# Stacked 128-row operands for the recurrence of a hybrid transformer kernel, with the last solve result in two banks copied by two engines

## The diff under test

K and B of a chunk are laid side by side in one 128-column block, so that one matmul has both as its 128 output rows, and their transposes, and V with U, are stacked as 128-row operands. In `products` a pair has 8 matmuls in place of 12, and in `quads` 12 in place of 20. V is transposed twice, so a pair has five transposes, and the token copy is 640 columns wide. The unit-diagonal tile E1D has both chunks' halves (256 columns, not 128). The last round writes its result into two banks; ScalarE copies 64 rows of one and VectorE 64 rows of the other, and `quads` waits for both. VectorE's copies stand after its fixed other work of the group. The preparation steps 6 to 10 are put in another order and write by chunk.

```diff
...
-        TOK = [mix[:, b:b + 512].rearrange("p (a t) -> p a t", a=4) for b in pb]
+        TOK = [mix[:, b:b + 640] for b in pb]
+        KB = [[mix[:, b + 256 * ck:b + 256 * ck + 128] for ck in range(2)] for b in pb]
+        VU = [[mix[:, b + 384 + 128 * ck:b + 512 + 128 * ck] for ck in range(2)] for b in pb]
...
-        FAR, D1 = heads(1280), heads(1920)
-        E1D, D2T, D4I, W_, Y_ = heads(512), heads(640), heads(1920), heads(1536), heads(1664)
-        W1 = heads(640)
-        SQUARES = [mix[:, b + 640:b + 640 + 1536].rearrange("p (a s) -> p a s", a=2)[:, :, 0:128] for b in pb]
-        D2 = pure_and_unit(1408)
-        NV = [mix[:, b + 1280:b + 1664].rearrange("p (h s) -> p h s", h=2) for b in pb]
+        FAR, D1 = heads(1408), heads(2048)
+        D2T, D4I, W_, Y_ = heads(768), heads(2048), heads(1664), heads(1792)
+        E1D = [mix[:, b + 1792:b + 2048].rearrange("p (h c t) -> p h c t", h=2, c=2) for b in pb]
+        W1 = heads(768)
...
-        LP = [mix[:, b + 768:b + 1280].rearrange("p (h a t) -> p h a t", h=2, a=4) for b in pb]
-        UG = [mix[:, b + 1536:b + 1792].rearrange("p (h a t) -> p h a t", h=2, a=2) for b in pb]
-        Qt = [mix[:, b + 1792:b + 1920].rearrange("p (c t) -> p c t", c=2) for b in pb]
-        tA, tK, tB, tV = range(4)
-        KA, KR, BA, BR = range(4)
+        NT, N2T, N4I = pure_and_unit(1920), pure_and_unit(640), heads(2048)
+        LP = [mix[:, b + 896:b + 1408].rearrange("p (h c a t) -> p h c a t", h=2, c=2, a=2) for b in pb]
+        G_ = heads(128)
...
+        def g_and_u(p, ck):
+            at, step = pb[p] + 128, 256 + 128 * ck
+            return mix[rows_of[1 - ck], at:at + 2 * step].rearrange("p (a s) -> p a s", a=2)[:, :, 0:128].rearrange(
+                "p a (h t) -> p h a t", h=2)
...
+        keys_of = [rows_[:, 4:8, :].rearrange("p a t -> p (a t)") for rows_ in row_of]
+        new_keys, old_keys = [[v.rearrange("p (q c t) -> p q c t", c=4, t=CH)[:, :, cut, :] for v in keys_of]
+                              for cut in (slice(0, 4, 3), slice(1, 3))]
...
+        def keys_at(ht, d, t, ck):
+            at = 256 * (d * T // 128 + t) + 128 * ck
+            return keys_of[ht][:, at:at + 128]
+
+        def a_and_r(ht, d, t, ck, hs):
+            at, step = d * T + 128 * t + 64 * (1 - ck), 2 * T + 64 * (2 * ck - 1)
+            return row_of[ht].rearrange("p a t -> p (a t)")[hs, at:at + 2 * step].rearrange(
+                "p (a s) -> p a s", a=2)[:, :, 0:64]
...
-                        nc.gpsimd.tensor_tensor(E1D[p], LP[p][:, :, BA, :],
-                                                eye64[:, :].unsqueeze(1).to_broadcast([128, 2, 64]), ADD).then_inc(
-                                                    diag_sb(), 1)
+                        nc.gpsimd.tensor_tensor(E1D[p], LP[p][:, :, :, PA, :],
+                                                eye64[:, :].unsqueeze(1).unsqueeze(1).to_broadcast([128, 2, 2, 64]),
+                                                ADD).then_inc(diag_sb(), 1)
...
-                        tiles = [(hd, rows_of[hd], rows_of[ck], rows_of[1 - ck],
-                                  slice(128 * t + 64 * ck, 128 * t + 64 * ck + 64)) for ck in range(2) for hd in range(2)]
-                        for hd, hs, cs, os, c in tiles:
-                            mm(ps[2 * p + hd][cs, 128:256], H[hs, B_ + d, c], H[hs, d:d + 3:2, c], start=True, stop=True)
-                        for hd, hs, cs, os, c in tiles:
-                            mm(ps[2 * p + hd][cs, 256:320], H[hs, A_ + d, c], H[hs, B_ + d, c], start=True, stop=True)
-                        for hd, hs, cs, os, c in tiles:
-                            last = mm(ps[2 * p + hd][cs, 0:128], H[hs, K_ + d, c], H[hs, d:d + 3:2, c], start=True, stop=True)
+                        tiles = [(hd, rows_of[hd], ck, rows_of[1 - ck]) for ck in range(2) for hd in range(2)]
+                        for hd, hs, ck, os in tiles:
+                            mm(ps[2 * p + hd][:, 128 * ck:128 * ck + 128], keys_at(ht, d, t, ck)[hs, :],
+                               a_and_r(ht, d, t, ck, hs), start=True, stop=True)
+                        for hd, hs, ck, os in tiles:
+                            last = mm(ps[2 * p + hd][os, 256:320], a_and_r(ht, d, t, ck, hs)[:, 0, :],
+                                      keys_at(ht, d, t, ck)[hs, 64 * (1 - ck):64 * (2 - ck)], start=True, stop=True)
                         last.then_inc(prod_ps(), 1)
...
-                        tr(b0[:, 256:384], H[:, A_ + d, c], ident)
-                        tr(b0[:, 384:512], H[:, K_ + d, c], ident)
-                        tr(b1[:, 256:384], H[:, B_ + d, c], ident)
+                        tr(b0[:, 384:512], keys_at(ht, d, t, 0), ident)
+                        tr(b1[:, 0:128], row_of[ht][:, d, c], ident)
+                        tr(b1[:, 128:256], keys_at(ht, d, t, 1), ident)
+                        tr(b1[:, 256:384], ush[:, 4 + ht, c], ident)
                         tr(b1[:, 384:512], ush[:, 4 + ht, c], ident).then_inc(tok_ps(), 1)
...
-                                    last = mm(ps[2 * p][own_, c], LP[p][own_, hd, KA, :], TOK[p][own_, tV, c],
+                                    hd, ck, cs, os = halves[i]
+                                    last = mm(ps[2 * p][own_, c], LP[p][cs, hd, ck, PA, :], VU[p][ck][cs, c],
                                               start=True, stop=True)
...
-                                    last = mm(ps[2 * p][own_, 128 * hd:128 * hd + 128], N4I[p][far, hd, :],
+                                    last = mm(ps[2 * p + halves[i][1]][own_, 128 * hd:128 * hd + 128], N4I[p][far, hd, :],
                                               VV[p][far, hd, :], start=True, stop=True)
...
                             e.wait_ge(ug_sb.sem, ug_sb.upto(l, base + n + 1))
-                            tiles = [(rows_of[hd], hd, ps[2 * p + ck], rows_of[ck], slice(64 * hd, 64 * hd + 64))
+                            e.wait_ge(ug_dve.sem, ug_dve.upto(l, base + n + 1))
+                            tiles = [(rows_of[hd], hd, ck, ps[2 * p + ck], rows_of[1 - ck], slice(64 * hd, 64 * hd + 64))
                                      for hd in range(2) for ck in range(2)]
-                            for o, hd, b, r, ho in tiles:
-                                mm(b[o, 0:128], UG[p][r, hd, 0, :], b_and_br(p, r, hd), start=True, stop=True)
-                            for o, hd, b, r, ho in tiles:
-                                mm(b[o, 128:192], TOK[p][r, tK, ho], TOK[p][r, tV, ho], start=True, stop=False)
-                            for o, hd, b, r, ho in tiles:
-                                mm(b[o, 128:192], TOK[p][r, tB, ho], UG[p][r, hd, 1, :], start=False, stop=True)
-                            for o, hd, b, r, ho in tiles:
-                                mm(b[o, 192:256], TOK[p][r, tV, ho], LP[p][r, hd, KR, :], start=True, stop=False,
-                                   skip_group_check=True)
-                            for o, hd, b, r, ho in tiles:
-                                last = mm(b[o, 192:256], UG[p][r, hd, 1, :], LP[p][r, hd, BR, :], start=False,
-                                          stop=False, skip_group_check=True)
+                            for o, hd, ck, b, os, ho in tiles:
+                                mm(b[o, 0:128], G_[p][os, hd, :], b_and_br(p, os, hd, ck), start=True, stop=True)
+                            for o, hd, ck, b, os, ho in tiles:
+                                mm(b[o, 128:192], KB[p][ck][:, ho], VU[p][ck][:, ho], start=True, stop=True)
+                            for o, hd, ck, b, os, ho in tiles:
+                                last = mm(b[o, 192:256], VU[p][ck][:, ho], LP[p][:, hd, ck, PR, :], start=True, stop=False,
+                                          skip_group_check=True)
                             last.then_inc(qmn_ps(), 1)
...
-                            act(TOK[p].rearrange("p (b a) t -> p b (a t)", b=2), PS[:, 2 * p:2 * p + 2, 256:512],
+                            act(TOK[p], PS[:, 2 * p:2 * p + 2, :].rearrange("p b t -> p (b t)")[:, 384:1024],
                                 ACT.Copy).then_inc(tok_sb(), 1)
...
-                            act(UG[p].rearrange("p h a t -> p (h a t)"), ps[2 * p][:, 0:256],
-                                ACT.Copy).then_inc(ug_sb(), 1)
+                            act(g_and_u(p, 0), ps[2 * p][rows_of[1], 0:256].rearrange(
+                                "p (h a t) -> p h a t", h=2, a=2), ACT.Copy).then_inc(ug_sb(), 1)
...
                     elif step == 6:
 
-                        own.after(V.tensor_scalar(k_, a_, par[:, PR_KA + t:PR_KA + t + 1], omka[:, t:t + 1], MUL, ADD))
+                        own.after(V.tensor_tensor(a_, a_, grown, MUL))
                     elif step == 7:
-                        own.after(V.tensor_tensor(k_, k_, ush[:, 2 + t:3 + t, :].to_broadcast([128, 2, T]), MUL))
+                        own.after(V.tensor_scalar(grown, grown, omka[:, t:t + 1], None, MUL))
```

(110 more changed lines are left out.)

## The computation

```python
def rwkv_scan(s0, r, w, k, v, kk, a, reverse):
    def step(S, inp):
        r_t, w_t, k_t, v_t, kk_t, a_t = inp
        S = (S * w_t[:, :, None, :]
             - jnp.einsum('bhvk,bhk->bhv', S, kk_t)[..., None] * (kk_t * a_t)[:, :, None, :]
             + v_t[..., None] * k_t[:, :, None, :])
        return S, jnp.einsum('bhvk,bhk->bhv', S, r_t)
...
def rwkv_mix(u, s_fwd, s_bwd, p):
    ...
    for d, (s0, rev) in enumerate(((s_fwd, False), (s_bwd, True))):
        a_d = rwkv_heads(a[:, :, d])
        k_d = k * (1.0 + (a_d - 1.0) * k_a)
        s_fin, y_d = rwkv_scan(s0, r, jnp.exp(rwkv_heads(log_w[:, :, d])), k_d, v, kk, a_d, rev)
    ...
```

## Where the time went without the edit

| | before |
|---|---|
| time, median of 3 (lowest to highest) | 1859.25 us (1853.97 to 1861.21) |
| profiled execution, its time and span | 1855.64 us, 1853.6 us |
| granted TensorE clock, mean | 0.994 |
| busy: TensorE matmul / VectorE / ScalarE / GpSimd | 94% / 57% / 43% / 20% |
| TensorE instructions (matmul passes) | 19693 |
| `products`, busy of L1354, L1356, L1358 | 18.3, 12.7, 16.9 us |
| `quads`, busy of L1537, L1539, L1541, L1543, L1546 | 20.0, 14.5, 14.8, 14.2, 14.6 us |
| transposes, busy of L1371 to L1374 | 11.7, 10.9, 10.9, 10.9 us |
| ScalarE token copy L1940, 128x512, x40 | 598 ns each |

### Profiler output for the unedited kernel

One profiled execution on the slowest core, in us unless ns is written; L12 is line 12 of the kernel. 1 busy time (PEld: TensorE's weight loads), 2 busy tenths in 40 slices (PEclk: granted clock), 3 DMA queues, 4 the chain that ended last, 5 costly groups with the idle time before them and its releaser, 6 DMA issues. The chain is left out here.

```text
span 1853.6 us, 46184 instructions
## 1 busy us (share of the span) xinstructions
PE 1747.6 (94%) x19693; PEld 1633.2 (88%) x19693; DVE 1061.9 (57%) x2328; ACT 800.0 (43%) x1723; POOL 369.5 (20%) x306
## 2 busy tenths in 40 slices
PE   7999988889999999999999998888899999999997
PEld 5999776778899999999989987767798999999997
DVE  3444667663394573838454546676618737465563
ACT  3342555542453351525443346465316525334352
POOL 3254010122202003020324520101132020201112
PEclk9999999999999999999999999999999999999999
DMA  9653600003622313231337244000021232323311
GB/s 338 202 135 110 191 5 3 4 6 98 184 71 83 90 55 108 60 112 52 98 107 198 72 157 96 6 2 7 25 69 46 69 91 81 101 62 86 85 55 57
DMA packets 215974, 161.11 MB, mean 87 GB/s; under 512 B 21969, under 2 KB 213147, under 8 KB 215771
## 3 DMA queue, kind: packets, MB, share of 16 engines
q1 hardware_dynamic: 213818, 156.13, 28.9%
q0 software_dynamic: 1952, 2.03, 0.4%
HBM read 154.99 MB, written 3.15 MB: 85 GB/s over the span
## 5 line engine op out<-in xcount | busy, mean ns | idle before, releaser
L2619 DVE SCALAR_TENSOR_TENSOR x<-PS,mod,x 128x320 f32<-128x320 f32 (+2 forms) x240 | 90.8, 434 | 293.6 <-PE PS L1071 293.6
L1106 PE MATMUL PS<-T_hi,wsplit 128*128 128x320 f32 x768 | 169.9, 309 | 0.0
L811 POOL TENSOR_TENSOR SfR<-ring,SfR 128x768 fp32r<-128x768 f32 (+1 forms) x24 | 41.1, 1713 | 582.3 <-ACT SfR L1750 582.3
L1070 PE MATMUL PS<-in_hi,win 128*128 128x320 f32 x480 | 149.7, 320 | 1.7 <-ACT mix L1818 1.0
L1071 PE MATMUL PS<-in_hi,win 128*128 128x320 f32 x480 | 144.7, 309 | 0.0
L1070 PE MATMUL PS<-hid_hi,wsplit 128*128 128x320 f32 x440 | 133.0, 310 | 0.0
L1071 PE MATMUL PS<-hid_hi,wsplit 128*128 128x320 f32 x440 | 132.5, 309 | 0.0
L1106 PEld LDWEIGHTS PS<-T_hi,wsplit 128*128 128x128 f32 x768 | 128.5, 188 | 0.0
L1106 PE MATMUL PS<-h_hi,wsplit 128*128 128x320 f32 x576 | 127.6, 309 | 0.0
L1106 PE MATMUL PS<-T_lo,wsplit 128*128 128x320 f32 x384 | 118.7, 309 | 0.0
L2054 ACT ACTIVATE wsplit<-Sf 128x512 fp32r<-128x512 f32 x96 | 59.8, 629 | 130.1 <-DVE Sf L2669 72.3
(11 more groups left out here) (536 smaller groups left out, 5407.3 us busy)
## 6 DMA issues: line engine op xcount, KB each, us to landing
ring<-in_w_ada SPq DMA_DIRECT2D x47, 1024.0 KB, 7.9
ring<-in_ffn_w_in SPq DMA_DIRECT2D x88, 512.0 KB, 5.1
ring<-in_ffn_w_out SPq DMA_DIRECT2D x16, 768.0 KB, 4.5
ring<-in_ffn_w_out SPq DMA_DIRECT2D x16, 640.0 KB, 4.0
ring<-in_w_in SPq DMA_DIRECT2D x7, 1024.0 KB, 9.8
ring<-in_w_in SPq DMA_DIRECT2D x10, 512.0 KB, 5.7
ring<-in_w_in SPq DMA_DIRECT2D x16, 256.0 KB, 5.5
ring<-in_w_out SPq DMA_DIRECT2D x16, 256.0 KB, 6.6
```

The costliest lines, as they stand in the source:

```text
L811: nc.gpsimd.tensor_tensor(lo, raw_w, hi, SUB).then_inc(wl_ready(), 1)
L1070: mm(lat[:, 0:TH], w, v[:, 0:TH], start=(n == 0), stop=(n == total - 1))
L1106: last = mm(bank[:, 0:TH], (w_lo if p == 1 else w_hi)[:, k, :], (v_lo if p == 2 else v_hi)[:, k, :], start=(q in (A11, A12, S1_) and k == ...
L2619: last = V.scalar_tensor_tensor(x[:, m, a:b], bank[:, at:at + b - a], mod[:, gate_at + m, s:s + 1], x[:, m, a:b], MUL, ADD)
```

## Measured

The edit cost 1.1% of the run time.

The changed kernel takes 1875.79 us (median of 4, 1873.52 to 1887.75) against 1858.95 us (median of 4, 1853.97 to 1861.21) for the kernel before: 16.8 us more, a ratio of 1.0107 with a 95% interval of 1.0059 to 1.0156. The ratio is that of the means, which lie 19.9 us apart; one execution of 1887.75 us makes the interval wide. It is slower, as forecast, but by about twice the 9 us of the sum.

A forecast was written before the change was run, and what follows sets the result against it. Time was taken to be set by a chain hopping between engines, not one engine; 4.4 + 1 + 2 + 4 + 1 - 1 - 2 gave about 9 us slower: 1868 us, between 1855 and 1878.

The forecast's parts named there:

- E1D: GpSimd's unit-diagonal tile, made double width: estimated 0.2 to 0.3 us more, pushing a matmul back in every group, 2 us.
- The step that failed: Products and quads: fewer but wider passes share the array two ways instead of four; time stays, perhaps 1 us lost.
- The gain on the other side: Products and quads: about 900 fewer passes save 0.3 us a pair, 12 us, giving 1855 us or less; chance of faster 0.16.
- Fifth transpose: TensorE, ahead of dependent work: a fifth transpose for each of 40 pairs, started 0.11 us apart, adds 4.4 us.
- Wider token copy: The 640-column copy adds an estimated 0.1 us where a group waits for it, 1 us in all.
- Unit diagonal of double width: GpSimd's unit-diagonal tile, estimated 0.2 to 0.3 us longer, pushes back a waiting matmul in every group: 2 us.
- VectorE's half copy: Last copy before quads: halving gains nothing; VectorE's half comes 0.6 us later in some six or seven of ten groups, 4 us.
- The 3 us that were to come back: The shorter preparation step after round 3 returns 1 us, and overlaps hide some 2 us more.

## Afterwards

### Why the direction was right and the size was wrong

**The main cause.** The wider operands did not pay for the added transposes and waits (9.7 us, below) but lengthened TensorE's own work by 14 us. They make TensorE switch between tile shapes (64x128 and 64x64 in the products, 128x64 and 64x64 in the quads), about four times for each of 40 pairs, and at each switch the weight loads no longer run ahead of the matmuls. A pair's products went from about 0.6 to 0.91 us and its quads from 0.69 to 1.04 us, though the passes fell from 64 to 40. With the products alone put back to 64x64 tiles they took 0.60 us, the ten groups' fronts (from the first transpose to the second round) fell by 6.0 of the 11.8 us that they had lost, and the tails (from the quads to the end of the state chain) by 1.3. With the quads alone put back, the tails without their idle time fell by 6.7 us. That is 14 us for the shapes. A reordering of the quads with the same matmuls and one more pair of switches took 1889.0 us in place of 1875.8, and the two switches cost 0.27 us where a pair stood alone. Wide tiles by themselves cost nothing: between switches two 128x64 passes started every 0.059 us, four 64x64 passes every 0.058. The Trainium skill, TensorEngine Tiling (Array Packing), Key Properties, says that a change of the tiling mode drains the engine, while a change of tile inside one mode does not. The traces agree, at 0.11 to 0.18 us for each switch.

**The step that failed** was that wider passes would leave the time of products and quads as it is, with 1 us lost. It measured 14 us: products 7.3 (6.0 in fronts, 1.3 in tails), quads 6.7. Locally the quads lost 0.35 us in each of 40 pairs, 14 us, but only about half reached the chain: from the first quads to the first state step it was 1.76 us before and 2.09 after, 0.33 us for two pairs, as TensorE had waited there for VectorE before.

**The gain on the other side did not come by the path named.** The strongest way to a faster kernel, by the prediction, was that some 900 fewer passes shorten products and quads, by 12 us. They did not. A smaller gain showed elsewhere, in TensorE's idle time that waited for nothing visible. In the tails it was 2.8 us before the change and 0.0 in all five profiled kernels with wide quads; with the quads put back to 64x64 tiles it was 7.4 us, with products and quads put back 6.7. Inside the groups as a whole it was 14.2 us before and 8.1 after, but two other orders with the same 18773 passes had 11.9 and 12.4, so a part of that fall is chance. How these idle times arise was not tried.

**What undoing the shapes gives back.** With the quads alone put back the kernel took 1878.7 us although each pair's quads were 0.34 us shorter. With products and quads both put back it took 1871.6 us, 14.2 us above the kernel before in place of 16.8. So the 14 us of the switches are not a gain that one has by returning to 64x64 tiles: 8.7 us more of idle time in the groups, and stretches at the lower clock, stood against it, and how much is left is not shown, as the intervals overlap.

**Fifth transpose: right.** The prediction took 4.4 us. Without it (and with 64x64 products) each of six fronts was 0.44 us and each of four 0.11 us shorter, and four tails 0.2 us: 3.9 us.

**Wider token copy: right in length, not seen as a wait.** The copy took 707 ns in place of 598, the 0.1 us of the estimate. But TensorE waited for it 0.25 us in four groups both before and after, so the 1 us forecast for it does not show; what it adds beyond that is inside the 2.7 us given to GpSimd below.

**Unit diagonal of double width: right.** It took 639 ns in place of 411, and TensorE waited for it 0.3 us in each of ten groups, 3.0 us in all, where 2 were forecast.

**VectorE's half copy: right as a wait, 3.1 us where 4 were forecast.** ScalarE's copy of 64 rows took 374 ns, its copy of 128 rows had taken 387, so the split shortened nothing, and the quads waited 0.64 us for VectorE behind its own 1.54 us step. With the copies put ahead of that step the quads waited no more, but the state factors did (8.7 to 12.5 us), and the kernel took 1883.6 us. The Trainium skill, TensorEngine Tiling (Array Packing), PSUM Bottleneck, advises both engines for such copies. Here ScalarE's full copy of the first two pairs had ended at 264.78 us, before TensorE was free at 264.82, so the advice had nothing to shorten.

**The 3 us that were to come back** (1 us for a shorter preparation step of VectorE, 2 us for overlaps) show in no stage: the middles, between fronts and tails, rose by 3.4 us, with VectorE's wait alone 3.1 of it.

**The sum.** In the profiled runs the fronts' 11.8 us are products 6.0, the fifth transpose 3.1 and GpSimd about 2.7. The middles' 3.4 us are VectorE's wait, 3.1, and 0.3. The tails' 5.9 us are products 1.3, the fifth transpose 0.8 and the quads 3.8, which is about 6.7 less the 2.8 of idle time that went. Time outside the groups was 3.3 us less in the changed kernel, part of it by the granted clock (0.83 before, 1.00 after in one stretch of 20 us), and 17.9 us are left. So the shapes make 11.1 us (14 less the idle time), the transposes and waits 9.7. The quads' 3.8 and GpSimd's 2.7 are remainders, and each profile is one execution; 3.3 us outside the groups and the idle times differ from execution to execution.

### What to carry to other kernels

Count the changes of tile shape, not only the passes: 64x64 tiles that fill all four quarters of the array lost nothing to wider operands here, and every switch between shapes cost 0.11 to 0.18 us. A stacked operand can be expected to pay only if neighbouring work has its shape too, or if shapes are grouped so that many matmuls share a switch; no run here tried such a grouping. Before a copy is split between two engines, look whether it ends any wait, and what the second engine has in front of it and behind it.

### What was not expected of the hardware

With 640 more passes in the quads TensorE's unexplained idle time in the tails was 7.4 us, and with the wide quads there was none, in five profiles of five. That cancelled the shorter quads. And in all six variants the granted clock fell to 1.2 GHz somewhere inside the groups, which it did in neither the kernel before nor the changed one: for instance from 364 to 373 us with the quads split, where it made one front 1.7 us longer than in the changed kernel. So kernels that differ by a few microseconds are compared stage by stage, in groups whose clock is at its full level.
